# 32 modulation tiles of the last norm: from TensorE in the scan to VectorE in the first attention

## The edit

The 32 tiles leave `w_mods` and enter `w_half_rows`, as 64 half rows of 128 x 1024 (512 KB). A new stage of rows, `att0`, has two places, the halves of `ROW_EXTRA`. Each of the 32 steps of the first attention now makes two products on VectorE. The condition's half row lies in `ROW_OUT`, in SBUF. In the scan, the loads, matmuls, copies and additions of the 32 tiles go.

```diff
+    ROW_ATT0 = [ROW_EXTRA[:, 0:HALF], ROW_EXTRA[:, HALF:UNIT]]
...
+        def row_att0(e):                                  # the DMA queue
+            if e % 32 == 0:
+                sp.wait_ge(sem("row_used"), ROW_FIRST["att0"] + e)
+                sp.dma_start(ROW_OUT[:].unsqueeze(1), CONDS[:, 2:3, HALF * (e // 32):HALF * (e // 32 + 1)].broadcast_to([P, 1, HALF])) \
+                    .then_inc(sem("cond_rows"), 16)
+            row_load("att0", e, dram["w_half_rows"][32 + e])
...
+                if l == 0:                                # w_in0: the units of the attention
+                    one(40)
+                    for g in range(32):
+                        row_att0(2 * g)
+                        row_att0(2 * g + 1)
+                        if g % 2 == 0 and g < 26:
+                            one(41 + g // 2)
+                        elif g in (26, 28):
+                            one(54 + (g - 26) // 2, dram["w_out0"][(g - 26) // 2])
+                    return
...
-                    if t < 32:                            # the loads of the scan
-                        b = t % 2 if t < 24 else 0
-                        sp.wait_ge(sem("mod_mm"), M_SSM + (t - 1 if t <= 24 else t))
-                        mod_load(BUF_SSM[b], b, M_SSM + t)
...
-            if t < 32:                                    # TensorE in the scan
-                q, at_ = t // 4, t % 4
-                if at_ == 0:
-                    pe.wait_ge(sem("mod_out"), Q_SSM + q)
-                b = t % 2 if t < 24 else 0
-                loads = (23, 7)[b] + (t // 2 if t < 24 else t - 12) + 1
-                mod_unit(AUX[3], at_, BUF_SSM[b], b, 16 * loads)
...
-            if t % 4 == 3 and t < 32:
-                mod_sums(AUX[3], PT_SSM, Q_SSM + t // 4)
...
-                mod_part(PT_SSM, AUX[3], Q_SSM + t // 4)  # ScalarE in the scan
...
+        def rows_att0(e):                                 # VectorE
+            half, m = e // 32, e % 32
+            if e == 0:
+                dve.wait_ge(sem("row_out"), ROW_DONE["in0"])
+            if m == 0:
+                dve.wait_ge(sem("cond_rows"), 33 + 16 * half)
+            place = row_landed("att0", e)
+            total = mod_col(144 + m, 2) if half else ROW_PART[:, m:m + 1]
+            V.scalar_tensor_tensor(place, place, 1.0, ROW_OUT[:], ALU.mult, ALU.mult, accum_out=total) \
+                .then_inc(sem("row_used"), 1)
+            if e == 63:
+                row_bias(ROW_ALL["att0"], 144, 32, 2, 3, 0).then_inc(sem("row_out"), 1)
...
                 if g + 2 < steps:                         # VectorE in attention(l)
                     combined(g + 2)
+                if l == 0:
+                    rows_att0(2 * g)
+                    rows_att0(2 * g + 1)
...
-                mod_add(AUX[3], Q_SSM + j - 1, 144 + 4 * (j - 1))   # VectorE in the scan
```

More of the change, by code:

```diff
@@ L96, in lay_out @@
     mods = np.concatenate([tiles_of(w) for w in (a["w_mod"][0], a["w_mod"][1], a["w_mod_2"][0])])[first]
-    out["w_mods"] = np.concatenate([mods[:32], mods[48:64], mods[144:176]])
+    out["w_mods"] = np.concatenate([mods[:32], mods[48:64]])
     early = np.concatenate([mods[32:48], mods[64:80]])
@@ L100, in lay_out @@
                                     rows_of(mods[128:144], 0), rows_of(mods[128:144], 1), rows_of(mods[176:192], 0), rows_of(mods[176:192], 1)])
-    rows = rows_of(mods[80:96])
-    out["w_half_rows"] = np.concatenate([rows[:, :, :HALF], rows[:, :, HALF:]])
+    rows, more = rows_of(mods[80:96]), rows_of(mods[144:176])
+    out["w_half_rows"] = np.concatenate([rows[:, :, :HALF], rows[:, :, HALF:], more[:, :, :HALF], more[:, :, HALF:]])
     order2 = list(range(24, 32)) + list(range(24)) + list(range(32, 64))
@@ L326, in build @@
     r2 = lambda *starts: [R2[:, a:a + UNIT] for a in starts]
-    M_OUT0, M_SSM, Q_OUT0, Q_SSM = 32, 48, 8, 12
+    M_OUT0, Q_OUT0, Q_SSM = 32, 8, 12
     BUF_OUT0, PT_OUT = r2(10240), R2[:, 9216:9728]
-    BUF_SSM, PT_SSM = [R3[:, 2048:4096], R2[:, 8192:10240]], R2[:, 11776:12288]
     BUF_START = [R3[:, UNIT * n:UNIT * (n + 1)] for n in range(4)] + [MODW[:, n, :] for n in (2, 3, 6, 7)]
@@ L343, in build @@
     ROW_UP = [ROW_EXTRA[:]]
-    ROW_STAGES = {"in0": (ROW_IN0, 34), "out0": (ROW_OUT0, 34), "in1": (ROW_IN1, 33), "out1": (ROW_OUT1, 18), "up": (ROW_UP, 18)}
+    ROW_STAGES = {"in0": (ROW_IN0, 34), "att0": (ROW_ATT0, 64), "out0": (ROW_OUT0, 34), "in1": (ROW_IN1, 33), "out1": (ROW_OUT1, 18), "up": (ROW_UP, 18)}
     ROW_FIRST, ROW_LANDED = {}, {}
@@ L353, in build @@
         _row += _n
+    ROW_DONE = {name: n + 1 for n, name in enumerate(ROW_STAGES)}
     ROW_ALL = {name: ROW_FIRST[name] + ROW_STAGES[name][1] for name in ROW_STAGES}
@@ L561, in unit, with one @@
                     raw_half(t % 2, half, weights)
-            def one(n):
+            def one(n, weights=None):
                 for half in range(2):
                     sp.wait_ge(split_ready, 2 * (u0 + n - 1) - 1 + half)
-                    raw_half(n % 2, half, dram[name][n])
+                    raw_half(n % 2, half, dram[name][n] if weights is None else weights)
             if name in ("w_in0", "w_in1"):
@@ L598, in stream @@
                 start = 20
+                if l == 0:
[8 more added lines that the diff above has]
+                    return
             if name == "w_out0":
-                two(0)
                 two(1)
@@ L1145, in _ @@
                 rotate2(0)
-        pe.wait_ge(sem("mod_out"), Q_SSM + 8)
         scores2(0)
@@ L1533, in _ @@
                 root(lower, "fin")
-        act.wait_ge(sem("row_out"), 3)
+        act.wait_ge(sem("row_out"), ROW_DONE["in1"])
         for k in range(KT):
@@ L1589, in tile2 @@
         def tile2(n, between=None):
-            for name, at_, count in (("ssm_w", 40, 8), ("ssm_x", 44, 16), ("mod_sel", 46, Q_SSM + 8), ("ssm_c", 48, 16),
-                                     ("mod_mm", 56, M_SSM + 32)):
+            for name, at_, count in (("ssm_w", 40, 8), ("ssm_x", 44, 16), ("ssm_c", 48, 16)):
                 if n == at_:
@@ L1663, in _ @@
             tile2(SCAN_0 + t, (lambda: tables((t + 1) // 2)) if t % 2 == 1 and t < 30 else None)
-            if t % 4 == 3 and t < 32:
-                mod_part(PT_SSM, AUX[3], Q_SSM + t // 4)
             if SCAN_0 + t == 38:
@@ L1737, in _ @@
         root(lower, "b2")
-        act.wait_ge(sem("mod_out"), Q_SSM + 8)
+        act.wait_ge(sem("row_out"), ROW_DONE["att0"])
         for k in range(KT):
@@ L2248, in _ @@
             attention(l)
-            dve.wait_ge(sem("row_out"), (1, 3)[l])
+            dve.wait_ge(sem("row_out"), ROW_DONE[("in0", "in1")[l]])
             if l == 0:
@@ L2520, in gelu_inner @@
             V.scalar_tensor_tensor(x, x, 1.0, g, ALU.add, ALU.mult).then_inc(sem("gelu_in"), 1)
-        mod_add(AUX[3], Q_SSM + 7, 172)
         variances(0)
@@ L2643, in _ @@
         own.end(FFN // 2 - 18)
-        dve.wait_ge(sem("row_out"), 5)
+        dve.wait_ge(sem("row_out"), ROW_DONE["up"])
         with dve.Fori(0, 8) as i:
```

## The computation

```python
# the first block, two layers
shift, scale, gate = split(silu(c) @ w_mod[l] + b_mod[l], 3)
hx = rmsnorm(x, norm_g[l]) * (1 + scale) + shift
... # differential attention, pooling, convolution; then w_out
# the second block
sh1, sc1, g1, sh2, sc2, g2 = split(silu(c_2) @ w_mod_2 + b_mod_2, 6)
h = rms_norm(x, norm1_g_2) * (1 + sc1) + sh1
... # proj = h @ w_in_2; state space scan, attention, merge, w_out_2
h2 = rms_norm(x, norm2_g_2) * (1 + sc2) + sh2     # sh2, sc2: what the change is about
up = causal_dwconv(h2 @ w_up_2, conv_w_2, conv_b_2)
x = x + g2 * ((silu(gt) * val) @ w_down_2)
```

## The kernel as it stood

| what | before |
|---|---|
| median of 3 runs | 3083.16 us (3075.05 to 3087.46) |
| the profiled execution, its own time | 3088.41 us |
| its span | 3086.6 us |
| mean granted TensorE clock | 0.976 |
| PE busy | 2944.9 us, 95% |
| VectorE (DVE) busy | 1589.7 us, 52% |
| ScalarE (ACT) busy | 1458.0 us, 47% |
| GpSimd (POOL) busy | 1810.5 us, 59% |
| HBM read | 615.44 MB |

### Its profile

One profiled execution on the slowest core, in us unless ns is written; L12 is line 12 of the kernel. 1 busy time (PEld: TensorE's weight loads), 2 busy tenths in 40 slices (PEclk: granted clock), 3 DMA queues, 4 the chain that ended last, 5 costly groups with the idle time before them and its releaser, 6 DMA issues.

```text
span 3086.6 us, 51487 instructions
## 1 busy us (share of the span) xinstructions
PE 2944.9 (95%) x19441; PEld 2534.5 (82%) x19441; DVE 1589.7 (52%) x2757; ACT 1458.0 (47%) x2239; POOL 1810.5 (59%) x756
## 2 busy tenths in 40 slices
PE   7799999999899989999988999999999999999999
PEld 5688886777678888888877888899987888888888
DVE  2487973555423669058679876674324444442000
ACT  3222223566322532268545675675445555555443
POOL 1244443222234664455665555677887888888997
PEclk9899999999999999999988999999999999999999
DMA  9767322121676793243765775444554666665565
GB/s 393 305 259 273 140 97 87 64 69 62 232 270 227 299 400 139 75 137 111 283 245 200 257 275 203 158 151 154 187 190 171 234 235 218 240 211 189 203 203 184
DMA packets 144029, 619.54 MB, mean 201 GB/s; under 512 B 15968, under 2 KB 17296, under 8 KB 120848
## 3 DMA queue, kind: packets, MB, share of 16 engines
q1 hardware_dynamic: 142736, 612.38, 55.5%
q10 hardware_dynamic: 1152, 5.24, 0.5%
HBM read 615.44 MB, written 2.12 MB: 200 GB/s over the span
## 4 chain that ended last, share of the span: by engine, by line
issue 47%; POOL 28%; PE 23%; POOLq 1%; DVE 0%; DVEq 0%
POOL w_low L676 28%; PE bank L711 16%; PE bank L712 8%; POOLq L671 0%; POOLq L675 0%; POOLq L676 0%; DVE region L1865 0%; DVE region L1868 0%; DVEq L1865 0%; POOLq L2659 0%
## 5 line engine op out<-in xcount | busy, mean ns | idle before, releaser
L676 POOL TENSOR_TENSOR w_low<-raw,w_high 128x1024 fp32r<-128x1024 f32 x752 | 1810.3, 2421 | 1265.2 <-ACT w_high L1220 1262.3
L1220 ACT ACTIVATE w_high<-raw 128x1024 fp32r<-128x1024 f32 x752 | 793.1, 1057 | 887.2 <-PE bank L724 430.5
L722 PE MATMUL bank<-h,w_high 128*128 128x256 f32 (+1 forms) x2816 | 954.5, 339 | 16.5 <-POOL w_low L676 15.1
L723 PE MATMUL bank<-h,w_high 128*128 128x256 f32 (+1 forms) x2816 | 937.4, 333 | 0.0
L724 PE MATMUL bank<-h,w_low 128*128 128x256 f32 (+1 forms) x2816 | 937.3, 333 | 0.0
L722 PEld LDWEIGHTS bank<-h,w_high 128*128 128x128 f32 x2816 | 539.7, 192 | 96.4 <-issue 28.1
L711 PE MATMUL bank<-h,w_high 128*128 128x512 f32 x1664 | 592.3, 400 | 8.5 <-POOL w_low L676 4.4
L724 PEld LDWEIGHTS bank<-h,w_low 128*128 128x128 f32 x2816 | 539.2, 191 | 51.1
L723 PEld LDWEIGHTS bank<-h,w_high 128*128 128x128 f32 x2816 | 539.7, 192 | 49.8 <-issue 0.7
L712 PE MATMUL bank<-h,w_low 128*128 128x256 f32 x1664 | 469.3, 282 | 0.0
L711 PEld LDWEIGHTS bank<-h,w_high 128*128 128x128 f32 x1664 | 315.1, 189 | 87.8 <-POOL w_low L676 5.7
(11 more groups left out here) (256 smaller groups left out, 3465.6 us busy)
## 6 DMA issues: line engine op xcount, KB each, us to landing
raw<-in_w_in SPq DMA_DIRECT2D x344, 512.0 KB, 4.2
raw<-in_w_up SPq DMA_DIRECT2D x176, 512.0 KB, 3.6
region<-in_w_mods SPq DMA_DIRECT2D x76, 1024.0 KB, 5.4
region<-in_w_rows SPq DMA_DIRECT2D x55, 1024.0 KB, 7.8
raw<-in_w_out SPq DMA_DIRECT2D x96, 512.0 KB, 4.8
raw<-in_w_down SPq DMA_DIRECT2D x96, 512.0 KB, 4.2
row_extra<-in_w_rows SPq DMA_DIRECT2D x41, 1024.0 KB, 6.9
row_extra<-in_w_half_rows SPq DMA_DIRECT2D x22, 512.0 KB, 5.8
```

What stands on the lines that cost most here:

```text
L676: nc.gpsimd.tensor_tensor(WL[s][:, part], RAW[s][:, part], WH[s][:, part], ALU.subtract) \
L722: nc.tensor.matmul(bank[:, 0:n], WH[slot][:, w], h, start=first and j == 0, stop=False)
L723: nc.tensor.matmul(bank[:, 0:n], WH[slot][:, w], l, start=False, stop=False)
L1220: return nc.scalar.activation(out, in_, func, **kw)
```

## A guess before measuring

The prediction took TensorE to bound both the scan and the first attention. It summed -31 us for the scan and +9 us for the attention's products, first loads and uneven steps to -22 us: 3061 us, range 3042 to 3086.

## On the chip

Faster: a run takes 1.4% less time than it did.

The changed kernel took 3043.98 us (median of 5 runs, 3027.13 to 3049.36), beside 3083.16 us for the kernel before in the same session (5 runs, 3075.05 to 3088.32). The ratio is 0.986, with a 95% interval of 0.9828 to 0.9892: 1.4% faster, 39 us by the medians and 43 us by the ratio. The forecast was 22 us.

What follows compares the result with a forecast made beforehand.

Steps and rivals of the forecast that it cites:

- The first step: In the scan: TensorE sets the pace, so taking work away there gives time back; 31 us counted as gain.
- the scan's term: In the scan: 31 of the 34.6 us that 1,024 modulation matmuls keep PE busy count as gain.
- The pinch: In some scan turns VectorE becomes the limit, so only 31 of the 34.6 us of matmuls are gained.
- The step on the attention: In the first attention: 64 products, 78 us, fit some 100 us of idle VectorE; 9 us added, also for first loads.
- The doubt: In the attention: products with both factors in SBUF might take the scan's 2,816 ns instead of 1,218 ns.
- the strongest way to a slower kernel: In the attention: products of 2.8 us, 180 us in all, make VectorE the limit; about 3132 us, slower at 0.12.

## Looking back

### Why the prediction was right in direction and too small

The change made the kernel 1.4% faster (ratio 0.986, interval 0.9828 to 0.9892), where 22 us, 0.7%, had been forecast. The main cause: the scan, which TensorE paced, became 44.3 us shorter (282.1 to 237.8 us from its first input to the first sum of squares behind it). Of these, 24.1 us are the modulation matmuls, measured by putting them alone back into the changed kernel, and the other 20.2 us the folds and loads that went with them. The attention that took the work over became no longer (its end at 802.7 and 801.1 us). A fold is what joins the sums of four tiles: a copy on ScalarE, 4 small matmuls, and an addition on VectorE.

The first step said that TensorE limits the scan and that the time comes from there. That was right. Turns of the scan of 15.97 and 17.16 us became 14.3 us on average.

The step that failed is the scan's term: 31 us, for the matmuls alone, with the folds at nothing and the loads said only to move from one stage to another. It was wrong in both directions, and the two errors partly cancelled, which is luck. The matmuls are worth 24.1 us of the scan: put back alone into the changed kernel, without loads and folds, they made it 261.9 us long. Of their 34.6 us the rest is not gained, mostly because without them VectorE's scan pinches: TensorE waits 9.4 us for it, and waited 2.1 with them. The pinch had been foreseen, but at 3.6 us instead of 10.5.

Left out of the sum were the folds and the loads. With the folds left out of the kernel before, the scan took 262.4 us instead of 282.1: 19.7 us. In the steady part a fold is 1.19 us, in every second turn (17.16 instead of 15.97 us), 9.5 us for eight. The other 10 us or so lie in the last turns, where the folds met the loads: with only the last eight loads out, the scan took 271.3 us, 10.8 less. These eight tiles shared one buffer, so the DMA queue asked for the raw weights late, ScalarE waited 24.8 us for them, and TensorE waited up to 5.4 us for the copy behind. With that wait its granted clock fell to 0.50, which cost some 4 us more by an estimate from the 40 matmuls that ran in 11 us. Without folds the same late weights cost only 0.5 us (262.4 us with all loads, 261.9 without any).

In the order loads, folds, matmuls the parts are 10.8 + 9.4 + 24.1 us, and the 9.4, a difference of two traces (271.3 and 261.9), agrees with eight folds of 1.19 us. In another order they come out otherwise: with three quarters of the matmuls left out and all else kept, the scan was only 15.8 us shorter.

How this could have been seen: of the scan's turns one had been read, from a start to the next, 15.97 us. The turn behind it, in the same timeline, took 17.16, and it holds a fold. And the scan's last 60 us had not been looked at, where one turn took 24.6 us.

The step on the attention charged 9 us and was too cautious: no run shows any of it. 64 products of 1,454 ns are 93 us, against some 100 us in which VectorE had waited; its waits for scores fell to 12.0 us, and with each product cut to 64 columns the attention ended no earlier (802.7 us). Scores are asked for two steps ahead, so a short delay on VectorE need not reach TensorE; that this is the reason is argued from the code, and that none arrived is measured. The reasoning that the products fit into the idle time was right, with little to spare: VectorE was busy 225.0 of 255 us, and with every product made twice the attention ended 84.9 us later.

The doubt was that both factors lie in SBUF: such a product had taken 2,816 ns on average in the scan, and the prediction put that to waits for GpSimd's subtraction. It had the right mechanism. Both factors in SBUF make a product of 1,215 ns wait for a running subtraction of GpSimd, but most met none. One that did, in the timeline of DVE, with GpSimd's behind it:

```profile
643.48 1.22 DVE L2043 SCALAR_TENSOR_TENSOR row_extra<-row_extra,row_product 128x1024 f32<-128x1024 f32 x1
...
644.62 3.40 DVE L2043 SCALAR_TENSOR_TENSOR row_extra<-row_extra,row_product 128x1024 f32<-128x1024 f32 x1
```

```profile
644.05 2.90 POOL L690 TENSOR_TENSOR w_low<-raw,w_high 128x1024 fp32r<-128x1024 f32 x1 [3.57 <-ACT w_high L1224]
```

The second product ends 1.1 us behind GpSimd's end at 646.95, about one product's length, and GpSimd's own 2.90 us are longer than its median of 2.41, as it began while the first product ran. The Trainium skill, "SBUF — State Buffer", section "Who interferes with whom", states that a VectorE instruction with two SBUF inputs and a GpSimd instruction that reads SBUF exclude each other, and that the one issued first holds the other up for its whole length. By that rule, the trace agrees: 3.40 us for the product that came second, 1.22 for the one before. What seems to decide the cost is how often the two meet (no run varied it): GpSimd was busy 81 of 255 us in the attention but 151 of 270 in the scan before, where the 2,816 ns had been read. So the strongest way to a slower kernel, every product at 2.8 us, did not come about.

### What to carry to other kernels

When work leaves a stage, price all of it from that stage's timeline: its hand-overs and its loads as well as its instructions, and over a whole period, not one gap between two starts. Here the matmuls were 24.1 of 44.3 us; the rest were folds and a queue behind a single buffer, and half of that rest sat in the last turns, which no mean over the stage shows. Two costs that meet, as folds and late loads did, are not two terms of a sum: leaving out either removed the same 10 us. When work goes to an engine that waits, its idle time in that stage is a good bound, up to the point where it is used up, as long as the waiting work is asked for ahead.

### What the runs showed of the hardware

The last stages, the same code in all kernels, ran at one of two speeds, whatever the kernel. From the last norm's gains to the end the kernel before took 848.9 us and the changed one 833.2; but with narrow products the changed kernel took 848.1, and with the last eight loads out the kernel before took 833.6. The other four traces have 848.8, 848.2, 834.4 and 833.9. Windows of 100 us in the first four profiles, in that order (PE busy and its matmuls, PEld, DVE, ACT, POOL, granted clock, DMA share, GB/s):

```profile
2500.00:2600.00 100.00, 100.00 (x567) 86.67 (x566) 41.37 (x88) 56.76 (x89) 85.57 (x36) 1.00 0.64 222
```

```profile
2500.00:2600.00 100.00, 100.00 (x579) 87.47 (x578) 40.67 (x86) 58.23 (x91) 85.94 (x37) 1.00 0.69 236
```

```profile
2500.00:2600.00 100.00, 100.00 (x568) 86.68 (x567) 40.14 (x85) 57.27 (x89) 84.14 (x36) 1.00 0.66 225
```

```profile
2500.00:2600.00 100.00, 100.00 (x579) 87.45 (x578) 42.74 (x89) 58.35 (x91) 85.50 (x37) 1.00 0.67 229
```

567 or 579 matmuls in the same time, at a granted clock of 1.00 both times, 2% apart. What sets the speed stayed open; no run here was made for it. It is worth 15 us in a profiled span, which is most of why the spans differ by 61.2 us and the scan by 44.3, and why parts of 10 to 20 us are read here from stretches of the trace.

TensorE's granted clock can turn a short wait into a longer loss. In the scan of the kernel before TensorE stood still for 5.43 us, and the clock was 0.53 in the 11 us from 1900 to 1911; with the last eight loads out, or with the folds out, no such wait was left in the last turns and the clock was 1.00.
